# Block 1 of a three-block transformer kernel: another order of its gate products, head transposes and recurrence products, and a second bank for head outputs

## The chip, the cores and the metric

The kernel runs as one program on one core of a Trainium2 chip. The metric is device time in microseconds (us) of one execution, as the median of several runs. A core has a tensor engine (PE; its weight loads are listed apart as PEld), a vector engine (DVE), a scalar engine (ACT), a GpSimd engine (POOL) and a queue engine (SP) that issues the loads of the weight stream. Each engine works its own list of instructions strictly in order, and engines wait for each other by semaphores.

## The reference

256 tokens of width 1024 pass through one block of a first kind ("block 1") and two layers of a second kind. All is float32. Block 1 is a gated feed-forward, then a mixer, then another gated feed-forward. The change lies in the mixer:

```python
u = rms_norm(x, mix_norm) @ w_in
lru_x, lru_g, mq, mk, mv, cq = split(u)
xb = causal_depthwise_conv(lru_x)
r, i = sigmoid(xb_blocks @ a_w + a_b), sigmoid(xb_blocks @ x_w + x_b)
a = exp(-8 * r * softplus(-lam));  mult = sqrt(-expm1(2 * log_a))
h = associative_scan(a * h_prev + mult * i * xb)
y_lru = h * gelu(lru_g)
q, k, v = rms_norm(heads(mq)), rms_norm(heads(mk)), heads(mv)      # 4 heads of 64, causal, ALiBi
qc, kc  = rms_norm(heads(cq)), rms_norm(heads(mem_k))              # 4 heads of 64, over 256 memory rows
y_moba, y_mem = softmax(q k) v, softmax(qc kc) mem_v
x = x + concat(y_lru, y_moba, y_mem) @ w_out
```

## The kernel before

Every weight matrix comes in "units" of 128 x 2048 floats through a ring of three buffers (`raw`). ACT rounds a unit to its high part `hi` (`split_high`), DVE subtracts to get the low part `lo` (`split_low`, which also frees the ring place for SP's next load), and PE makes three products (hi by hi, hi by lo, lo by hi) for each step. All engines' lists are written out by hand; the order of the code is the order of execution.

The mixer of block 1 uses these units by name: `B1_QK` (two units, q and k heads), `B1_VC` (two units, v and the queries `cq` of the memory attention), `B1_LRU_G` (two units, the gate branch of the recurrence), `B1_OUT` (four units, the output projection). PE's results go to three rotating banks of PSUM, `work[:, f % 3, :]`, where f counts the "fills"; a fill may begin when the fill three before has been copied out (`bank_free`, on the semaphore `evac_done`). The other banks (`acc` 0 to 3 and `work` 3) hold scores and head outputs.

Before the change PE runs `rows` of QK and of VC; the eight small gate products of the recurrence (`lru_xb` by `a_w` and `x_w`, L1811); the transposes of the normalised heads q, k and mem_k through the rotating banks (`head_turn`, L1620); the scores of the first pair of heads (L1758); the transposes of mem_q. Then four turns p = 0 to 3, one for each pair of heads: half a unit of LRU_G (24 products), the transposes of the pair's probabilities (`turn`, L1768), the products with v of the pair before (`values`, L1776), and the scores of the pair after. Both tiles of head outputs that are alive share one bank (`acc` 3, by halves), and a new tile waits for the low part of the one before (`tile_lo`). Then come the values of the last pair, and the output projection in two halves: the first half takes the attention's part of the mixed rows (units OUT+0 and OUT+1), the second the recurrence's part, after `lrulo_ready`.

ACT copies results out of the banks, makes the sigmoids of the gates (L800), the scaled transposed heads `headT` (L806), the exponentials of the scores (`exps`, L731), the copies of the transposed probabilities (`copy_pT`, L738), the high parts of the head outputs (L743), and for the recurrence an Exp and a Tanh for each of four channel tiles (L821, L822), a Sqrt (L836) and a Gelu (L838). Between functions of different tables it loads a table (ACT_TABLE_LOAD). DVE normalises heads (`head_roots` sums squares and asks POOL for a power; `head_scaled` waits for it and scales), scores (`score`, L1171), divides by the sums (`normalise`, L1178 and L1182), makes the low parts of head outputs (L1191), and for the recurrence three products for each channel tile (L1292 to L1296), then one product over all, the scans (L1315), the product with the gate (L1318) and the low part of the result (L1321), for which PE's second half of the output projection waits. POOL raises variances to the power of minus one half (L562).

Of the kernel before, what the change touches and what calls it, by code (L numbers as in the profile page):

```python
# [80 lines left out]
F1_MEM, F1_LRU_X, F1_QK, F1_VC, F1_GATE, F1_FILLS = 0, 2, 4, 6, 8, 18  # L81
F1_LRU_G = (16, 17)
F1_HEADS = {"q": 12, "k": 13, "mem_k": 14, "mem_q": 15}
# [13 lines left out]
HEADS = {"q": 0, "k": 1, "mem_q": 2, "mem_k": 3}  # L97
FIRST_NSA = 2
# [124 lines left out]
def build(nc, stream, b1_params, l_params, post_in, x_in, mem1_in, mem2_in, pos_in, const_in, alibi_in, out):  # L223
    with ExitStack() as ctx:
# [162 lines left out]
        lrulo_ready, gelu_ready = sem("lrulo_ready"), sem("gelu_ready")  # L387

# [78 lines left out]
        def tile_bank(t):  # L467

            return acc[:, 3, T * (t % 2):T * (t % 2) + T]

# [133 lines left out]
        def _(act):  # L604
# [135 lines left out]
            def high_tile(sec, n, job):  # L740
                if job.tile_done:
                    act.wait_ge(values_done, sec.at(*PAIRS, n // 2 + 1))
                    nc.scalar.activation(tile_dst(sec, job.tile)[0], tile_bank(job.tile), ACT.Copy).then_inc(tile_hi, 1)  # L743
# [44 lines left out]
            split_high(sec, B1_VC + 2)  # L788
            split_high(sec, B1_VC + 3)
            for i in range(TT):  # L790
                bank = by_unit(sec, F1_VC + i, B1_VC + 1)
                nc.scalar.activation(v_sb[:, i, :, :].rearrange("p s n -> p (s n)"), bank[:, 0:T], ACT.Copy)
                nc.scalar.activation(heads1[:, i, 8:12, :].rearrange("p h d -> p (h d)"), bank[:, T:2 * T],
                                     ACT.Copy).then_inc(evac_done, 1)
# [8 lines left out]
            def head_out(name):  # L803

                kind = HEADS[name]
                nc.scalar.activation(pair(headT, kind), by_small(sec, F1_HEADS[name], S1_HEADS[name]), ACT.Copy,  # L806
                                     scale=b1p("g_heads")[:, kind:kind + 1]).then_inc(evac_done, 1)

            for name in ("q", "k", "mem_k"):
                head_out(name)  # L810
            act.wait_ge(lam_ready, 1)
            act.wait_ge(evac_done, F1_GATE + 2)
            jobs = jobs_of(sec)
            for p in range(len(jobs) // 2):
                for n in pair_of(p):
                    exps(sec, n, jobs[n])
                if p == 0:
                    head_out("mem_q")
                if p < LRU_TILES // 2:
                    for c in (2 * p, 2 * p + 1):  # L820
                        nc.scalar.activation(lru_a[:, c, :], lru_r[:, c, :], ACT.Exp, scale=lam_t[:, 5, c:c + 1])  # L821
                        nc.scalar.activation(lru_m[:, c, :], lru_r[:, c, :], ACT.Tanh, scale=lam_t[:, 6, c:c + 1]).then_inc(lru_a_ready, 1)  # L822
                g, q = divmod(p, 2)
# [7 lines left out]
                high_piece(sec, B1_OUT + g, UNIT // 2 * q, UNIT // 2 * (q + 1))  # L831
            for n in pair_of(p):
                high_tile(sec, n, jobs[n])
            split_high(sec, B1_OUT + 2)
# [3 lines left out]
            nc.scalar.activation(lru_g, lru_g, ACT.Gelu_apprx_tanh).then_inc(gelu_ready, 1)  # L838
            split_high(sec, B1_OUT + 3)
# [166 lines left out]
        def _(dve):  # L1006
# [180 lines left out]
            def low_tile(sec, job):  # L1187
                if job.tile_done:
                    dve.wait_ge(tile_hi, sec.at(*TILES, job.tile + 1))
                    high, low = tile_dst(sec, job.tile)  # L1190
                    nc.vector.tensor_tensor(low, tile_bank(job.tile), high.bitcast(F32), ALU.subtract).then_inc(tile_lo, 1)  # L1191
# [31 lines left out]
            def head_roots(first, n):  # L1223

                for i in range(TT):
                    part, square = heads1[:, i, first:first + n, :], squares[:, i, first:first + n, :]
                    ins = nc.vector.tensor_tensor(square, part, part, ALU.mult)
                step.link(ins)
                for i in range(TT):
                    ins = nc.vector.reduce_sum(sums[:, 16 * i + first:16 * i + first + n], squares[:, i, first:first + n, :], axis=AX_X)  # L1230
# [37 lines left out]
            head_roots(0, 8)  # L1268
            split_low(sec, B1_VC + 2)
            head_scaled(4, 12, 4)  # L1270
            head_scaled(5, 0, 8)
# [896 lines left out]
```

## Time and profile before

| | |
|---|---|
| median of 3 runs | 1806.16 us (1805.4 to 1807.96) |
| the profiled execution, its own time | 1801.17 us |
| its span, first to last instruction | 1799.0 us |
| mean granted clock of PE | 0.995 of full speed |
| PE busy | 1764.0 us, 98% of the span |
| the chain of work that ended last, PE's share of the span | 91% |
| DVE, ACT busy | 1090.3 us (61%), 920.8 us (51%) |
| block 1's mixer from the end of the QK products to PE's second half of the output projection | 230.5 to 291.7 us of the span |

The profile lists what each engine did, how long it stood idle before an instruction, and which engine's work ended that idle time. All times inside the span count from its first instruction. The profiled execution is 5.0 us shorter than the median of the three runs.

### The profile page before, as it was taken

The numbers are of one execution on the slowest core, as the hardware profiler recorded it, in microseconds if no ns is written. First come the engines' busy times: TensorE is split into PE (matmuls) and PEld (weight loads), VectorE is DVE, ScalarE is ACT, GpSimd is POOL, SyncE is SP. The second block draws the span as 40 slices with busy tenths as digits, with TensorE's granted clock in tenths as the row PEclk, the third lists the DMA queues.
The fourth block names the chain that finished last, engine by engine and source line by source line (L and its number), as shares of the span: only waits on it lengthen the run. The fifth ranks groups of instructions, "written<-read, shape, count | busy, mean of one in ns | idle before, by whom it ended". The sixth has DMA issues, their size and how long they took to land.

```text
span 1799.0 us, 31794 instructions
## 1 busy us (share of the span) xinstructions
PE 1764.0 (98%) x12924; PEld 1631.4 (91%) x12924; DVE 1090.3 (61%) x1457; ACT 920.8 (51%) x1218; POOL 36.3 (2%) x60
## 2 busy tenths in 40 slices
PE   8999999999999999999999999999999999999998
PEld 8999877999999998888899999999989888989997
DVE  6555776655565565666676555755574657676554
ACT  5344565544444345476755444544454566654433
POOL 0000220000000000000000000000000000000000
PEclk9999999999999999999999999999999999999999
DMA  7555523555565545443355555555545443446552
GB/s 307 197 189 193 179 98 137 211 188 199 193 214 202 191 164 195 172 164 138 139 187 179 189 193 202 185 209 188 202 176 177 179 164 98 161 155 216 202 187 94
DMA packets 46689, 324.34 MB, mean 180 GB/s; under 512 B 5392, under 2 KB 5648, under 8 KB 8464
## 3 DMA queue, kind: packets, MB, share of 16 engines
q1 hardware_dynamic: 44208, 315.81, 48.9%
q10 hardware_dynamic: 2400, 7.38, 1.1%
q8 instruction: 60, 0.98, 0.2%
q14 instruction: 21, 0.17, 0.0%
HBM read 322.12 MB, written 1.05 MB: 180 GB/s over the span
## 4 chain that ended last, share of the span: by engine, by line
PE 91%; ACT 4%; DVE 3%; issue 1%; DMA 0%; POOL 0%; ACTq 0%; DVEq 0%; POOLq 0%
PE work L1525 20%; PE work L1527 20%; PE work L1526 20%; PE acc L1527 7%; PE acc L1526 7%; PE acc L1525 7%; PE work L1579 4%; PE acc L1776 2%; DVE lo L1012 1%; PE acc L1758 1%; ACT hi L610 1%; ACT prob L731 1%; PE acc L1768 1%; PE work L1626 0%; PE acc L1635 0%
## 5 line engine op out<-in xcount | busy, mean ns | idle before, releaser
L1012 DVE TENSOR_TENSOR lo<-raw,hi 128x2048 fp32r<-128x2048 f32 x280 | 640.3, 2291 | 345.4 <-ACT hi L610 344.8
L1525 PE MATMUL work<-xT_hi,hi 128*128 128x256 f32 x2656 | 739.0, 278 | 6.9 <-DVE lo L1012 6.8
L1527 PE MATMUL work<-xT_hi,lo 128*128 128x256 f32 x2656 | 734.8, 277 | 0.0
L1526 PE MATMUL work<-xT_lo,hi 128*128 128x256 f32 x2656 | 734.8, 277 | 0.0
L610 ACT ACTIVATE hi<-raw 128x2048 fp32r<-128x2048 f32 x280 | 534.9, 1914 | 387.9 <-PE work L1527 360.8
L1525 PEld LDWEIGHTS work<-xT_hi,hi 128*128 128x128 f32 x2656 | 499.4, 188 | 16.5 <-ACT headT L721 6.1
L1526 PEld LDWEIGHTS work<-xT_lo,hi 128*128 128x128 f32 x2656 | 499.5, 188 | 2.5
L1527 PEld LDWEIGHTS work<-xT_hi,lo 128*128 128x128 f32 x2656 | 499.4, 188 | 0.0
L1527 PE MATMUL acc<-hi,hT_lo 128*128 128x512 f32 x480 | 189.1, 394 | 0.0
L1526 PE MATMUL acc<-lo,hT_hi 128*128 128x512 f32 x480 | 188.2, 392 | 0.0
L1525 PE MATMUL acc<-hi,hT_hi 128*128 128x512 f32 x480 | 186.8, 389 | 0.0
L673 ACT ACTIVATE hT_hi<-h_sb 128x512 fp32r<-128x512 f32 x60 | 38.0, 634 | 194.7 <-PE acc L1527 185.8
L1526 PEld LDWEIGHTS acc<-lo,hT_hi 128*128 128x128 f32 x480 | 90.1, 188 | 18.4
L1527 PEld LDWEIGHTS acc<-hi,hT_lo 128*128 128x128 f32 x480 | 90.2, 188 | 18.0
L1525 PEld LDWEIGHTS acc<-hi,hT_hi 128*128 128x128 f32 x480 | 90.1, 188 | 17.6
L1108 DVE TENSOR_TENSOR hT_lo<-h_sb,hT_hi 128x512 fp32r<-128x512 f32 x60 | 41.5, 692 | 100.3 <-ACT hT_hi L673 100.2
L1104 DVE TENSOR_TENSOR h_sb<-silu_a,work 128x512 f32<-128x512 f32 x66 | 45.3, 686 | 60.9 <-PE work L1527 60.9
L1096 DVE TENSOR_TENSOR silu_a<-work,norm_row 128x512 f32<-128x512 f32 x66 | 45.6, 691 | 48.1 <-PE work L1527 41.3
L562 POOL TENSOR_TENSOR rstd<-var,neg_half 128x1 f32<-128x1 f32 (+3 forms) x30 | 24.7, 823 | 1741.5 <-DVE var L1027 1399.1
L731 ACT ACTIVATE prob<-prob,soft 128x256 f32<-128x256 f32 (+2 forms) x128 | 53.2, 421 | 3.1 <-DVE soft L1171 3.0
L1525 PE MATMUL work<-br_hi,hi 128*128 128x256 f32 x176 | 49.7, 283 | 0.0
L1171 DVE CUSTOM_DVE_ANT_0 prob<-acc,const 128x128 f32<-128x128 f32 (+2 forms) x90 | 24.1, 316 | 41.9 <-issue 41.9
(278 smaller groups left out, 2036.0 us busy)
## 6 DMA issues: line engine op xcount, KB each, us to landing
raw<-stream SPq DMA_DIRECT2D x298, 1024.0 KB, 4.8
mem_in<-mem ACTq DMA_DIRECT2D x3, 1024.0 KB, 6.4
post<-post ACTq DMA_DIRECT2D x6, 512.0 KB, 3.8
x<-x SPq DMA_DIRECT2D x2, 512.0 KB, 4.4
out<-x SPq DMA_DIRECT2D x4, 256.0 KB, 2.1
alibi<-alibi ACTq DMA_DIRECT2D x1, 768.0 KB, 9.5
params<-l_params SPq DMA_DIRECT2D x2, 328.0 KB, 5.3
params<-b_params SPq DMA_DIRECT2D x1, 534.0 KB, 10.0
```

The lines of the kernel that those rows point to most:

```text
L610: nc.scalar.activation(hi[:, s, :], raw[:, s, :], ACT.Copy).then_inc(hi_ready, 1)
L673: nc.scalar.activation(hT_hi.rearrange("p f t -> p (f t)"), h_sb, ACT.Copy).then_inc(hThi_ready, 1)
L731: nc.scalar.activation(p, p, ACT.Exp, bias=soft[:, n % 2, 0, i:i + 1], scale=-1.0, accum_out=soft[:, n % 2, 1, i:i + 1]).then_inc(exp_read ...
L1012: nc.vector.tensor_tensor(lo[:, s, :], raw[:, s, :], hi[:, s, :].bitcast(F32), ALU.subtract).then_inc(lo_ready, 1)
L1096: nc.vector.tensor_tensor(silu_a.rearrange("p (c t) -> p c t", c=2), work[:, 0, :].rearrange("p (c t) -> p c t", c=2), norm_row.unsqueeze( ...
L1104: nc.vector.tensor_tensor(h_sb, silu_a, work[:, 1, :], ALU.mult).then_inc(h_ready, 1)
L1108: nc.vector.tensor_tensor(low.rearrange("p f t -> p (f t)"), h_sb, high.rearrange("p f t -> p (f t)").bitcast(F32), ALU.subtract).then_inc ...
L1525: nc.tensor.matmul(dst, a_hi, b_hi, start=start, stop=False)
L1526: nc.tensor.matmul(dst, a_hi, b_lo, start=False, stop=False)
L1527: return nc.tensor.matmul(dst, a_lo, b_hi, start=False, stop=stop)
L1579: last = nc.tensor.matmul(work[:, part, T * c:T * c + T], w[:, s, at:at + P], a[:, kt, :], start=(turn, c, kt) == (0, 0, 0), stop=(turn, c ...
L1776: return nc.tensor.matmul(y, job.v(kt), probT[0:r, n % 2, at:at + T - span], start=job.first and kt == 0, stop=job.last and kt == job.key_ ...
```

## The change

It touches block 1's mixer only; no arithmetic is added or left out.

- PE makes the eight gate products directly after the QK products, ahead of VC. The fills are renumbered (18 become 15).
- PE makes the VC products as unit 0, then row half 0 of unit 1, then the transposes of q, k and mem_k, then row half 1 of unit 1. These transposes go to the score banks `acc` 0 to 2, which have no `bank_free`; a semaphore of their own, `headT_ready`, tells that they are copied out.
- mem_q is transposed in turn p = 1 after the LRU_G half, not in turn 0 before it. The sums for mem_q (`head_roots(8, 4)`) move on DVE behind the probabilities of pair 0, and the scaling (`head_scaled(6, 8, 4)`) between scores and probabilities of pair 1.
- ACT makes the four Exp and Tanh pairs before the exponentials of pair 0, two of them before and two behind the high parts of the units LRU_G and the head copies. The copies of VC's results move behind them.
- DVE makes the recurrence products of channel tiles 0 and 1 between and behind the scalings of the heads, ahead of the low parts of LRU_G; of tile 2 in turn 1; of tile 3 in turn 2.
- ACT splits half units of OUT before it copies the transposed probabilities; Sqrt and Gelu stand ahead of the high part of OUT+2. On DVE the low parts of the head outputs and of OUT are reordered, and OUT+3's low part stands behind L1321's.
- Head outputs alternate between two banks (`acc` 3 and `work` 0), so a tile waits for the low part of the tile two before.

```diff
-F1_MEM, F1_LRU_X, F1_QK, F1_VC, F1_GATE, F1_FILLS = 0, 2, 4, 6, 8, 18
+F1_MEM, F1_LRU_X, F1_QK, F1_GATE, F1_VC, F1_MEMQ, F1_FILLS = 0, 2, 4, 6, 10, 12, 15
...
+        def tile_bank(sec, t):
+
+            if sec.layer is None:
+                return (acc[:, 3, 0:T], work[:, 0, 0:T])[t % 2]
             return acc[:, 3, T * (t % 2):T * (t % 2) + T]
+
+        def head_bank(name):
+
+            return acc[:, EARLY_HEADS.index(name), :] if name in EARLY_HEADS else work[:, F1_MEMQ % 3, :]
...
             act.wait_ge(lam_ready, 1)
             act.wait_ge(evac_done, F1_GATE + 2)
+            lru_exps(0)
+            lru_exps(1)
+            split_high(sec, B1_VC + 2)
+            split_high(sec, B1_VC + 3)
+            for name in EARLY_HEADS:
+                head_out(name)
+            lru_exps(2)
+            lru_exps(3)
+            for i in range(TT):
+                bank = by_unit(sec, F1_VC + i, B1_VC + 1)
...
+            head_scaled(4, 12, 4)
+            lru_product(0)
+            head_scaled(5, 0, 8)
+            lru_product(1)
             split_low(sec, B1_VC + 2)
-            head_scaled(4, 12, 4)
-            head_scaled(5, 0, 8)
             split_low(sec, B1_VC + 3)
-            dve.wait_ge(evac_done, F1_VC + 2)
-            head_roots(8, 4)
-            head_scaled(6, 8, 4)
...
+                if p == 1:
+                    head_scaled(6, 8, 4)
                 for n in pair_of(p):
                     normalise(sec, n, jobs[n])
...
+                if p == 0:
+                    dve.wait_ge(evac_done, F1_VC + 2)
+                    head_roots(8, 4, qmemT.rearrange("p a t -> p (a t)").rearrange("p (i h d) -> p i h d", i=TT, d=HD))
+                elif p == 1:
+                    lru_product(2)
+                elif p == 2:
+                    low_tile(sec, jobs[pair_of(0)[-1]])
+                    xi = lru_product(3)
+                else:
+                    low_tile(sec, jobs[pair_of(1)[-1]])
+                    out_low(2)
+                    out_low(3)
...
+            rows_unit(sec, B1_VC, F1_VC, 0)
+            parts_ready(sec, B1_VC + 1)
+            vc_half(0)
             pe.wait_ge(heads_ready, 2)
-            for name in ("q", "k", "mem_k"):
+            for name in EARLY_HEADS:
                 head_turn(name)
+            vc_half(1).then_inc(unit_used, 1)
             jobs = jobs_of(sec)
-            pe.wait_ge(evac_done, F1_HEADS["k"] + 1)
+            pe.wait_ge(headT_ready, 3)
             scores(sec, 0, jobs)
             for p in range(len(jobs) // 2):
-                if p == 0:
+                g, q = divmod(p, 2)
+                channels(sec, B1_LRU_G + g, F1_LRU_G[g], begin=8 * q, end=8 * q + 8)
+                if p == 1:
+                    bank_free(sec, F1_MEMQ)
                     pe.wait_ge(heads_ready, 3)
                     head_turn("mem_q")
```

On PE, between the last VC product and the scores of pair 0, the rows before are these (`lru_xb` marks the gate products, `heads_54` the head transposes, `headT` the scores):

```order
L1811 MATMUL work<-lru_xb,params 128x256 [waits evac_done,xb_ready]
L1811 MATMUL work<-lru_xb,params 128x256
L1811 MATMUL work<-lru_xb,params 128x256 [waits evac_done]
...
L1620 MATMUL work<-const,heads_54 128x128 [waits evac_done,heads_ready]
L1620 MATMUL work<-const,heads_54 128x128 x3
L1620 MATMUL work<-const,heads_54 128x128 [waits evac_done]
...
L1758 MATMUL acc<-headT 128x128 [waits evac_done]
```

And with the change, from the end of the QK products to the same scores:

```order
L1832 MATMUL work<-lru_xb,params 128x256 [waits evac_done,xb_ready]
...
L1546 MATMUL work<-hi,xT_hi 128x512 [waits evac_done,lo_ready]
...
L1842 MATMUL acc<-const,heads_54 128x128 [waits heads_ready]
L1842 MATMUL acc<-const,heads_54 128x128 x11
L1546 MATMUL work<-hi,xT_hi 128x512
...
L1779 MATMUL acc<-headT 128x128 [waits headT_ready]
```

The gate products stand ahead of all 48 VC products, and twelve VC products now lie between the head transposes and the scores that need their copies.

On ACT, around the first exponentials of scores, the rows before are these (`lru_a` and `lru_m` are the Exp and the Tanh of the recurrence):

```order
L806 ACTIVATE headT<-work,params 128x512 [waits small_ready] x3
L731 ACT_TABLE_LOAD [waits scored,evac_done]
L731 ACTIVATE prob,soft<-prob,soft 128x128 [waits lam_ready]
L731 ACTIVATE prob,soft<-prob,soft 128x256 [waits scored]
...
L806 ACTIVATE headT<-work,params 128x512 [waits small_ready]
L821 ACTIVATE lru_a<-lru_r,lam_t 128x256
L822 ACTIVATE lru_m<-lru_r,lam_t 128x256
```

With the change:

```order
L812 ACT_TABLE_LOAD [waits evac_done]
L812 ACTIVATE lru_a<-lru_r,lam_t 128x256 [waits lam_ready]
L813 ACTIVATE lru_m<-lru_r,lam_t 128x256
...
L617 ACTIVATE hi<-raw 128x2048 [waits landed2,unit_used]
L617 ACTIVATE hi<-raw 128x2048 [waits landed0,unit_used]
L807 ACTIVATE headT<-acc,params 128x512 [waits small_ready] x3
L812 ACTIVATE lru_a<-lru_r,lam_t 128x256
...
L827 ACTIVATE v_sb<-work 128x256 [waits unit_used]
L828 ACTIVATE heads_54<-work 128x256
L738 ACTIVATE prob,soft<-prob,soft 128x128 [waits scored]
```

The table load, which waited for the first score, stands ahead of the recurrence's functions, two unit splits and the head copies; the last rows ahead of the first exponential are now VC's copies.

On DVE, in turn p = 1 from the last score to the next turn, the rows before are these:

```order
L1178 RECIPROCAL soft<-soft 128x2 [waits exp_ready]
L1182 TENSOR_SCALAR prob<-prob,soft 128x128 [waits dve_step]
L1182 TENSOR_SCALAR prob<-prob,soft 128x256
...
L1292 TENSOR_TENSOR lru_xb<-lru_xb,lru_i 128x256
L1295 TENSOR_TENSOR lru_y<-lru_a 128x256 [waits lru_a_ready]
L1296 SCALAR_TENSOR_TENSOR lru_m<-lru_y,lru_m 128x256 [waits dve_step]
...
L1021 TENSOR_TENSOR lo<-raw,hi 128x1024 [waits hi_piece]
L1168 MEMSET soft 128x2 [waits qk_ready]
```

With the change:

```order
L1252 TENSOR_TENSOR heads_54<-heads_54,rstd 128x256 [waits pow_ready]
L1252 TENSOR_TENSOR heads_54<-heads_54,rstd 128x256
L1191 RECIPROCAL soft<-soft 128x2 [waits exp_ready]
L1195 TENSOR_SCALAR prob<-prob,soft 128x128 [waits dve_step]
L1195 TENSOR_SCALAR prob<-prob,soft 128x256
...
L1285 TENSOR_TENSOR lru_xb<-lru_xb,lru_i 128x256 [waits evac_done]
L1287 TENSOR_TENSOR lru_y<-lru_a 128x256 [waits lru_a_ready]
L1288 SCALAR_TENSOR_TENSOR lru_m<-lru_y,lru_m 128x256 [waits dve_step]
L1034 TENSOR_TENSOR lo<-raw,hi 128x1024 [waits hi_piece]
L1181 MEMSET soft 128x2 [waits qk_ready]
```

The scaling of mem_q, which waits for POOL, stands ahead of the pair's probabilities, and one channel tile of the recurrence is left in this turn where there were two.

## Rows read from the trace of the kernel before

**Rows 1.** The page's costliest groups: busy us, mean ns of one, idle before.

```profile
L1012 DVE TENSOR_TENSOR lo<-raw,hi 128x2048 fp32r<-128x2048 f32 x280 | 640.3, 2291 | 345.4 <-ACT hi L610 344.8
...
L610 ACT ACTIVATE hi<-raw 128x2048 fp32r<-128x2048 f32 x280 | 534.9, 1914 | 387.9 <-PE work L1527 360.8
```

**Rows 2.** Stretches of the mixer: length, each engine's busy time, granted clock, DMA.

```profile
230.50:241.50 11.00, 11.00 (x50) 9.03 (x49) 8.76 (x16) 4.81 (x4) 6.92 (x2) 1.00 0.56 191
273.60:278.40 4.80, 2.73 (x17) 1.27 (x16) 2.45 (x3) 2.31 (x4) 0.00 (x0) 0.85 0.01 2
278.40:291.70 13.30, 12.20 (x50) 9.65 (x49) 11.01 (x11) 10.80 (x9) 0.00 (x0) 0.93 0.47 161
```

**Rows 3.** PE in order of time: start, us, what [idle before <-releaser].

```profile
245.08 1.13 PE L1811 MATMUL work<-lru_xb,params 128*128 128x256 f32 x4 [0.71 <-ACT lru_r L800]
246.04 1.88 PE L1620 MATMUL work<-const,heads 128*128 128x128 f32 x12
248.42 0.93 PE L1758 MATMUL acc<-headT 64*128 64x128 f32 x8 [0.50 <-ACT headT L806]
...
253.06 0.55 PE L1768 MATMUL acc<-const,prob 128*128 128x128 f32 x3 [0.37 <-DVE prob L1182]
...
260.04 0.87 PE L1776 MATMUL acc<-probT,v_sb 128*64 128x256 f32 x8
260.84 1.13 PE L1758 MATMUL acc<-headT 64*128 64x256 f32 x8
...
267.66 0.48 PE L1758 MATMUL acc<-headT 64*128 64x256 f32 x1
...
273.58 1.08 PE L1776 MATMUL acc<-probT,memv 128*64 128x256 f32 x8
276.74 1.77 PE L1776 MATMUL acc<-probT,memv 128*64 128x256 f32 x8 [2.07 <-DVE mix_lo L1191]
...
291.71 0.47 PE L1525 MATMUL acc<-hi,mix_hi 128*128 128x512 f32 x1 [1.11 <-DVE mix_lo L1321]
```

**Rows 4.** ACT in order of time, the same columns.

```profile
230.68 1.09 ACT L721 ACTIVATE heads<-work 128x512 f32<-128x512 f32 x2 [3.58 <-PE work L1527]
...
244.18 1.57 ACT L800 ACTIVATE lru_r<-work,params 128x256 f32<-128x256 f32 x4
...
249.94 1.28 ACT L731 ACT_TABLE_LOAD   x1 [0.99 <-DVE soft L1171]
251.23 0.40 ACT L731 ACTIVATE prob<-prob,soft 128x128 f32<-128x128 f32 x1
...
270.02 0.52 ACT L731 ACTIVATE prob<-prob,soft 128x256 f32<-128x256 f32 x1
...
274.77 0.60 ACT L738 ACTIVATE probT<-acc 128x512 f32<-128x512 f32 x1 [2.19 <-PE acc L1776]
...
280.75 1.28 ACT L836 ACT_TABLE_LOAD   x1
```

**Rows 5.** DVE in order of time, the same columns.

```profile
243.25 0.75 DVE L1227 TENSOR_TENSOR squares<-heads 128x256 f32<-128x256 f32 x2
...
257.87 0.17 DVE L1178 RECIPROCAL soft<-soft 128x2 f32<-128x2 f32 x1 [0.23 <-ACT prob L731]
...
259.42 0.42 DVE L1292 TENSOR_TENSOR lru_xb<-lru_xb,lru_i 128x256 f32<-128x256 f32 x1
...
262.82 0.42 DVE L1171 CUSTOM_DVE_ANT_0 prob<-acc,const 128x256 f32<-128x256 f32 x1
...
268.83 0.42 DVE L1171 CUSTOM_DVE_ANT_0 prob<-acc,const 128x256 f32<-128x256 f32 x1 [1.15 <-issue]
```

**Rows 6.** POOL in order of time, the powers for the heads.

```profile
232.20 2.04 POOL L562 TENSOR_TENSOR rstd<-var,neg_half 128x8 f32<-128x8 f32 x1 [5.71 <-DVE var L1232]
234.92 4.87 POOL L562 TENSOR_TENSOR rstd<-var,neg_half 128x16 f32<-128x16 f32 x1 [0.68 <-DVE var L1232]
245.06 1.64 POOL L562 TENSOR_TENSOR rstd<-var,neg_half 128x8 f32<-128x8 f32 x1 [5.26 <-DVE var L1232]
```

More of the change, by code:

```diff
@@ L742, in high_tile @@
                     act.wait_ge(values_done, sec.at(*PAIRS, n // 2 + 1))
-                    nc.scalar.activation(tile_dst(sec, job.tile)[0], tile_bank(job.tile), ACT.Copy).then_inc(tile_hi, 1)
+                    nc.scalar.activation(tile_dst(sec, job.tile)[0], tile_bank(sec, job.tile), ACT.Copy).then_inc(tile_hi, 1)
             sec = Section()
@@ L787, in _ @@
                 copy_out(by_unit(sec, F1_QK + i, B1_QK + 1), heads1[:, i, 0:8, :].rearrange("p h d -> p (h d)"))
[L788 to L794, printed above, removed]
             for w in range(4):
@@ L816, in _ @@
                     exps(sec, n, jobs[n])
-                if p == 0:
+                g, q = divmod(p, 2)
+                high_piece(sec, B1_OUT + g, UNIT // 2 * q, UNIT // 2 * (q + 1))
+                if p == 1:
                     head_out("mem_q")
[L819 to L823, printed above, removed]
                 if q == 1:
@@ L1190, in low_tile @@
                     high, low = tile_dst(sec, job.tile)
-                    nc.vector.tensor_tensor(low, tile_bank(job.tile), high.bitcast(F32), ALU.subtract).then_inc(tile_lo, 1)
+                    nc.vector.tensor_tensor(low, tile_bank(sec, job.tile), high.bitcast(F32), ALU.subtract).then_inc(tile_lo, 1)
             sec = Section()
@@ L1221, in _, with head_roots @@
             pads = step.mark(nc.vector.memset(lru_in[:, :, 0:CONV_W - 1], 0.0))
-            def head_roots(first, n):
+            def head_roots(first, n, scratch=squares):
                 for i in range(TT):
-                    part, square = heads1[:, i, first:first + n, :], squares[:, i, first:first + n, :]
+                    part, square = heads1[:, i, first:first + n, :], scratch[:, i, 0:n, :]
                     ins = nc.vector.tensor_tensor(square, part, part, ALU.mult)
@@ L1774, in value @@
                 at = sum(T - job.span(k) for k in range(kt))
-                y = tile_bank(job.tile)[job.row:job.row + job.m, span:T]
+                y = tile_bank(sec, job.tile)[job.row:job.row + job.m, span:T]
                 return nc.tensor.matmul(y, job.v(kt), probT[0:r, n % 2, at:at + T - span],
@@ L1781, in values @@
                 pe.wait_ge(pT_copied, sec.at(*JOBS, b + 1))
-                if jobs[a].first and jobs[a].tile:
-                    pe.wait_ge(tile_lo, sec.at(*TILES, jobs[a].tile))
+                banks = 2 if sec.layer is None else 1
+                if jobs[a].first and jobs[a].tile >= banks:
+                    pe.wait_ge(tile_lo, sec.at(*TILES, jobs[a].tile + 1 - banks))
                 tiles = range(jobs[a].key_tiles)
@@ L1803, in _ @@
             rows(sec, B1_QK, F1_QK)
-            rows(sec, B1_VC, F1_VC)
             pe.wait_ge(xb_ready, 2)
@@ L1835, in _ @@
                     if p + 1 == 2:
-                        pe.wait_ge(evac_done, F1_HEADS["mem_q"] + 1)
+                        pe.wait_ge(evac_done, F1_MEMQ + 1)
                     scores(sec, p + 1, jobs)
```

71 lines of the change are left out of this document (37 added, 34 removed).

## The prediction

> **What bounds it now.** I read the stretches first. In the mixer PE is full while it makes the VC products (11.00 of 11.00 us), but between 273.6 and 278.4 it works 2.73 of 4.80 us, and behind that its granted clock falls: 0.85 there, 0.93 in the next stretch [rows 2]. These are shares of two levels, 1.2 and 2.4 GHz. The other engines are never full for long, so the mixer is a chain of handovers, and its end is PE's second half of the output projection at 291.71 [rows 3]. I therefore follow PE in order of time and look at what ended each idle time. Four places matter: the last gate products wait 0.71 for ACT's sigmoids, the first scores 0.50 for the head copies, the last values 2.07 for a low part that frees their bank, and the second half of the output projection 1.11 for the recurrence's low part [rows 3]. A fifth does not show as an idle time of PE's: ACT first loads a table when pair 0's scores are there (1.28 us from 249.94) [rows 4].
>
> I work out the change as a lead: how much earlier than now each of PE's steps starts. What PE does ahead of 230.5 is unchanged, so the lead there is zero. Behind the mixer the order is unchanged too, and the chain of work that ended last is PE's for 91% of the span, so the lead at 291.71 is what the kernel gains.
>
> **Scores of pair 0: lead 0.9.** The gate products go to 230.5. Each pair of them is four records, 1.13 us with the drain behind the last [rows 3], 0.97 in a row of such, so three pairs take until 233.4; the last waits for the first sigmoids: QK's copies end at 231.8 (230.68 + 1.09), the table load takes 1.28, two sigmoids 0.8 (four take 1.57) [rows 4], so it starts at 234.0 and ends near 235.0. PE idles 0.6 there, as it does 0.71 now: nothing gained by itself. Then three quarters of VC's 11.0 us [rows 2] bring PE to 243.3, twelve transposes take 1.5 (1.88 less a wait inside it [rows 3], my estimate) to 244.8, and the last quarter of VC ends at 247.5. Are the heads ready? DVE scales them when POOL's long power is done, 234.92 + 4.87 = 239.8 [rows 6], and is done by 241.1, 2.2 us before PE comes. ACT: eight sigmoids until 236.2 (twice 1.57 [rows 4]), a table load to 237.4, four recurrence functions near 0.4 each to 239.1, two unit splits of 1.9 [rows 1] to 242.9, three head copies to 245.7. So the copies are ready 1.8 us before PE wants them at 247.5, against 248.42 now. What hides the copies is that last quarter of VC. Uncovered they would cost about 0.9, 245.7 less 244.8. The low parts of LRU_G follow the recurrence's first products on DVE, twice 2.3 [rows 1] from 242.2, done by 246.9, before PE reads them at 248.4.
>
> **Probabilities of pair 0: lead 2.3.** DVE scores by 248.55. ACT makes two more pairs of recurrence functions until 247.3 and copies VC until 248.9. It starts the exponentials at 248.95, where now they start at 251.23, behind the load [rows 4]. The load itself has gone to a place with 1.8 us of slack. PE's turn starts at 253.06 now and ends with the second head's probabilities, so it ends 2.3 earlier; PE itself gets there by 251.8 at the latest (247.5 and the 4.64 from scores to turn, less 0.37 idle [rows 3]), earlier still as mem_q's transposes are out of it.
>
> **Pair 1: lead falls to 1.6.** Here the change adds a wait. `head_roots(8, 4)` runs behind pair 0's probabilities at about 251.5 and takes 1.8 (243.25 to POOL's start at 245.06 [rows 5, 6]). The power of that shape took 1.64 while DVE stood idle and 2.04 while DVE worked [rows 6]; DVE scores beside it now, so I take 2.04: 255.4. Scaling takes 0.8, and behind it on DVE stand pair 1's probabilities; PE's transposes of mem_q wait there too. From the reciprocal to PE's values of pair 0 it is 2.17 now (257.87 to 260.04 [rows 3, 5]), so 256.2 + 2.17 = 258.4, a lead of 1.6; with 1.64 it is 2.0.
>
> The Trainium skill has a rule on this place: in "SBUF — State Buffer", section "Who interferes with whom", a DVE instruction with two SBUF inputs contends with a POOL instruction that reads SBUF, one with at most one does not. DVE's scores read PSUM and SBUF, so by the page the power here would take the undisturbed time, and the lead would be 0.4 larger; the two rows agree with it in direction only.
>
> **Pair 2: lead 2.4.** DVE starts pair 2's scores at 262.82, two channel tiles and a half split behind its reciprocal at 257.87 [rows 5]. One tile, three instructions of 0.42 [rows 5], leaves: DVE is free at 256.2 + 4.95 - 1.26 = 259.9. PE's scores start at 260.84 - 1.6 = 259.25, and DVE follows PE's start by 1.17 (267.66 to 268.83, pair 3 [rows 3, 5]): 260.4, 2.4 earlier.
>
> **Pair 3: lead 3.1.** Scores of pair 3 start on DVE at 268.83 - 2.4 = 266.4, but now the exponentials wait until 270.02 for a half split on ACT [rows 4, 5]. That split moves ahead of the copies, where ACT waited for PE, so they start 0.45 behind DVE, at 266.9: lead 3.1. The values of pair 2 start at 273.58 - 3.1 = 270.5 [rows 3].
>
> **Values of pair 3: lead 3.85, then 4.7.** The bank of their own takes away the wait for the low part, not that for the copies: ACT starts these at 274.77 - 3.1 = 271.7 [rows 4] and needs 1.1, so PE starts at 272.9. It idles about 1.35 where it idled 2.07 [rows 3]. The values took 1.77 at the low clock against 0.87 for such a group at the high one [rows 3]. I take the high clock: they end at 273.75, where the output's first half now starts in the stretch from 278.4 [rows 2].
>
> **Output: lead 6.5.** Now the first half works 12.2 us in its stretch at a clock of 0.93 [rows 2]; at the full one I take VC's 11.0 for as many products [rows 2]: 284.75. The recurrence's tail is the same list of work now and then: Sqrt's table load, Sqrt, product, scans, product, one split of a unit, low part. Now it is 280.75 to 291.71, 10.96 us [rows 3, 4]. It starts behind the last high part, some 0.5 after the values end, at 274.25, so PE is released at 285.2. The tail is what ends last: 0.45 us of idle, and 291.71 - 285.2 = 6.5.
>
> The sum: 0.9 + 1.4 - 0.7 + 0.8 + 0.7 + 0.75 + 0.85 + 1.8 = 6.5 us. The profiled execution took 1801.17 (span 1799.0 and 2.17 around it), so 1794.7 for its like; the median stands 5.0 higher, so **1799.7**, or 0.36% less. Moved loads cost nothing: two low parts come up to 7.4 us later and with them two stream loads, but their units are split at 262 and later, and no row of this stretch shows an engine waiting for a landing.
>
> **Rivals.**
>
> *The clock falls anyway (0.15).* 1.35 us of idle may be enough. A fall behind 276.74 [rows 2, 3] cost the values 0.9 and the output's first half 1.2. Of 2.0 us on PE, 0.45 lie beside the tail, which starts 0.9 later itself: lead 5.0, 1801.2.
>
> *POOL becomes the wait (0.10).* The power for mem_q takes as long as the 4.87 row [rows 6]: 2.8 more in front of pair 1's probabilities, lead 3.7, 1802.5. Against it: that row has twice the columns.
>
> *The change does not reach the end (0.09).* The tail is one chain; if ACT, which splits two units between Gelu and the high part of the recurrence's result, comes late, PE waits there as it does now (1.11). Two more splits of 1.9 [rows 1] on the path leave 2.7: 1803.5, no difference a measurement can tell. Against it: the product with the gate and DVE's own split run beside them.
>
> *Slower (0.06).* DVE's `lru_product(0)` stands ahead of the scaling of q and k, and waits for ACT's first Exp and Tanh, hence for sigmoids, a table load and POOL's series for lambda. PE wants the heads at 243.3, 2.2 us after they are ready. From there each microsecond is PE's: even at 8.7 late, slower from 12.3. Only a chain on ACT twice as long would do that; each of its links has a row at its present price.
>
> On ACT's links the Trainium skill differs: "ScalarE: Activation LUTs", section "What ACT_TABLE_LOAD costs", gives a drain of 1.38 us on top of each load. By it the exponentials of pair 0 would start about 1 us later and the lead would be some 5.5. The rows show no such drain: the load's 1.28 us ended at 251.22 and the exponentials began at 251.23 [rows 4].
>
> **Chances and range.** A measurement here tells about 0.2%, 3.6 us. The forecast has 0.60. The clock's case counts as faster; POOL's as 0.06 faster and 0.04 same; the third as 0.07 same and 0.02 faster. Faster 0.83, same 0.11, slower 0.06. Range 1797.5 to 1802.8: above, POOL's case; below, a power of 1.64, the other short steps half a microsecond better each, and the spread of the runs (some 1.3 us either way).
>
> **What would show it.** Right: no table load between scores and exponentials of pair 0; pair 1's reciprocal behind the scaling of mem_q; PE idle near 1.3 us ahead of the last values with the clock at 1.00 behind it; the second half of the output near 285. Wrong: idle of PE before the head transposes or the first scores, a new wait for VC's copies ahead of LRU_G, or a clock below 1.00 from 271 to 277.

## The result, and the profile after

| | before | changed | changed / before |
|---|---|---|---|
| first comparison, median us | 1805.4 (5 runs) | 1795.6 (5 runs, 1792.0 to 1798.8) | 0.9946 [0.9928, 0.9964] |
| profiled execution, its own time | 1801.17 | 1798.84 | |
| its span | 1799.0 | 1796.7 | |
| the mixer in it | 230.48 to 291.71: 61.2 | 233.85 to 287.69: 53.8 | |

The forecast of 1799.7 was 4.1 us too high, and 1795.6 lies below its range. The two spans differ by 2.3 us only, the medians by 9.8. So the mixer must be read apart from the rest. "Mixer" means from here on: from PE's start on the first product behind QK to its start on the second half of the output projection.

In the changed kernel's trace everything lies later by 3.37 us before the mixer begins: ACT starts the QK copies at 234.05, before at 230.68 [rows 4]. Take 3.37 off each time below to lay it beside [rows 3 to 6]. PE in order of time (start, us, what, idle before and its releaser):

```profile
233.85 2.84 PE L1832 MATMUL work<-lru_xb,params 128*128 128x256 f32 x12
237.34 1.13 PE L1832 MATMUL work<-lru_xb,params 128*128 128x256 f32 x4 [0.65 <-ACT lru_r L800]
...
246.57 1.47 PE L1842 MATMUL acc<-const,heads 128*128 128x128 f32 x12
250.74 0.93 PE L1779 MATMUL acc<-headT 64*128 64x128 f32 x8
254.43 1.00 PE L1789 MATMUL acc<-const,prob 128*128 128x128 f32 x6
259.14 0.63 PE L1842 MATMUL work<-const,heads 128*128 128x128 f32 x4
260.85 0.87 PE L1797 MATMUL acc<-probT,v_sb 128*64 128x256 f32 x8
...
272.87 1.08 PE L1797 MATMUL acc<-probT,memv 128*64 128x256 f32 x8
275.20 1.08 PE L1797 MATMUL work<-probT,memv 128*64 128x256 f32 x8 [1.24 <-ACT probT L745]
276.21 0.50 PE L1546 MATMUL acc<-hi,mix_hi 128*128 128x512 f32 x1
...
287.69 0.47 PE L1546 MATMUL acc<-hi,mix_hi 128*128 128x512 f32 x1 [0.21 <-DVE mix_lo L1341]
```

The head transposes (246.57) lie inside VC now. No idle time is left ahead of the scores (250.74) or of the transposed probabilities (254.43); before they waited 0.50 and 0.37 [rows 3]. The last values wait 1.24 instead of 2.07, for the copies and no longer for a low part. ACT, DVE and POOL in the same execution:

```profile
234.05 1.09 ACT L728 ACTIVATE heads<-work 128x512 f32<-128x512 f32 x2 [3.57 <-PE work L1548]
...
239.50 1.28 ACT L812 ACT_TABLE_LOAD   x1
...
252.19 0.40 ACT L738 ACTIVATE prob<-prob,soft 128x128 f32<-128x128 f32 x1
...
276.33 0.39 ACT L750 ACTIVATE mix_hi<-work 128x256 fp32r<-128x256 f32 x1 [0.91 <-PE work L1797]
276.73 1.28 ACT L848 ACT_TABLE_LOAD   x1
```

```profile
258.23 0.76 DVE L1252 TENSOR_TENSOR heads<-heads,rstd 128x256 f32<-128x256 f32 x2 [0.63 <-POOL rstd L569]
258.91 0.16 DVE L1191 RECIPROCAL soft<-soft 128x2 f32<-128x2 f32 x1
...
262.82 0.42 DVE L1184 CUSTOM_DVE_ANT_0 prob<-acc,const 128x256 f32<-128x256 f32 x1 [0.25 <-issue]
```

```profile
235.56 2.04 POOL L569 TENSOR_TENSOR rstd<-var,neg_half 128x8 f32<-128x8 f32 x1 [5.70 <-DVE var L1245]
238.28 3.01 POOL L569 TENSOR_TENSOR rstd<-var,neg_half 128x16 f32<-128x16 f32 x1 [0.67 <-DVE var L1245]
256.56 1.64 POOL L569 TENSOR_TENSOR rstd<-var,neg_half 128x8 f32<-128x8 f32 x1 [15.27 <-DVE var L1245]
```

The table load stands at 239.50, far ahead of the first exponential (252.19). The power for mem_q took 1.64, and DVE waited 0.63 for it; the long one took 3.01 where it was 4.87 [rows 6]. Two stretches of the same execution (columns as in [rows 2]), the last values with the output's beginning, and the rest of the output's first half:

```profile
274.00:278.80 4.80, 3.60 (x19) 2.65 (x20) 1.68 (x3) 3.81 (x6) 0.00 (x0) 1.00 0.56 205
278.80:287.70 8.90, 8.69 (x39) 6.80 (x38) 8.45 (x10) 7.37 (x7) 0.00 (x0) 1.00 0.11 19
```

The granted clock is 1.00 where before it was 0.85 and 0.93 [rows 2].

### The profile page after: what moved, and what is told of

It reads as the page before. It is cut to its first block, busy times and chain, and to the rows that moved or that the text cites. A ratio compares the mean times of both kernels' runs of the same rounds, so it can differ in the third digit from the quotient of the medians.

```text
span 1796.7 us, 31792 instructions
## 1 busy us (share of the span) xinstructions
PE 1766.0 (98%) x12924; PEld 1634.6 (91%) x12924; DVE 1089.8 (61%) x1457; ACT 921.3 (51%) x1218; POOL 34.4 (2%) x60
## 3 DMA queue, kind: packets, MB, share of 16 engines
HBM read 322.12 MB, written 1.05 MB: 180 GB/s over the span
## 4 chain that ended last, share of the span: by engine, by line
PE 93%; ACT 3%; DVE 2%; issue 1%; POOL 0%; DMA 0%; ACTq 0%; DVEq 0%; POOLq 0%
PE work L1546 21%; PE work L1548 20%; PE work L1547 20%; PE acc L1548 7%; PE acc L1547 7%; PE acc L1546 7%; PE work L1600 4%; PE acc L1797 1%; PE acc L1779 1%; DVE lo L1025 1%; ACT hi L617 1%; PE acc L1789 1%; ACT prob L738 1%; PE work L1647 0%; PE acc L1656 0%
## 5 line engine op out<-in xcount | busy, mean ns | idle before, releaser
L1547 PE MATMUL work<-br_lo,hi 128*128 128x256 f32 x176 | 49.3, 280 | 0.0
```

Source lines behind the costliest of these rows:

```text
L1547: nc.tensor.matmul(dst, a_hi, b_lo, start=False, stop=False)
```

## The experiments

Theory A: the change is worth what the mixer becomes shorter (some 7 us), and the rest of a span scatters by itself. Theory B: the change also shortens what stands behind the mixer, so that all of the 9.8 us are its own. All profiles and times together, with the rest worked out as span less mixer:

| kernel | mixer from, to | mixer | span | rest | median us (runs) | ratio to before |
|---|---|---|---|---|---|---|
| before | 230.48, 291.71 | 61.2 | 1799.0 | 1737.8 | 1805.4 (5) | |
| r1_before_again | 234.03, 294.57 | 60.5 | 1805.5 | 1745.0 | 1802.96 (12) | 0.9996 [0.9984, 1.0008] |
| r11_before_third | 230.46, 291.36 | 60.9 | 1802.3 | 1741.4 | 1804.47 (1) | |
| changed | 233.85, 287.69 | 53.8 | 1796.7 | 1742.9 | 1795.6 (5) | 0.9946 [0.9928, 0.9964] |
| r2_after_again | 229.82, 283.65 | 53.8 | 1796.0 | 1742.2 | 1798.4 (12) | 0.9969 [0.9954, 0.9983] |
| r9_after_third | 234.26, 288.11 | 53.9 | 1797.9 | 1744.1 | 1795.87 (7) | 0.9956 [0.9940, 0.9972] |
| r3_one_bank | 229.84, 284.48 | 54.6 | 1790.4 | 1735.8 | 1797.8 (10) | 0.9977 [0.9963, 0.9992] |
| r4_recurrence_back | 229.87, 288.34 | 58.5 | 1803.3 | 1744.8 | 1803.4 (10) | 0.9985 [0.9969, 1.0001] |
| r5_memq_behind | 234.17, 287.97 | 53.8 | 1800.4 | 1746.6 | 1796.57 (6) | 0.9947 [0.9933, 0.9961] |
| r6_pow_twice | 230.52, 287.58 | 57.1 | 1798.7 | 1741.6 | 1799.61 (4) | 0.9960 [0.9944, 0.9976] |
| r7_gates_alone | 233.93, 297.53 | 63.6 | 1806.4 | 1742.8 | 1807.1 (10) | 1.0006 [0.9995, 1.0017] |
| r8_before_fill | 229.61, 291.34 | 61.7 | 1803.9 | 1742.2 | 1807.97 (10) | 1.0016 [1.0005, 1.0028] |
| r10_heads_behind | 229.63, 286.71 | 57.1 | 1799.7 | 1742.6 | 1797.65 (10) | 0.9973 [0.9961, 0.9986] |

The first four runs shared runs of before with a median of 1804.7, r5 to r8 of 1804.8, r9 to r11 of 1803.34. Each of these three groups ran on one chip, another one for each group.

**r1_before_again, r2_after_again, r9_after_third, r11_before_third** (no edit).

> The kernel before, unchanged, once more, as the measure of what executions differ by. The mixer is the stretch from the end of the QK products to PE's second half of the output projection: 61.2 us in the profile of before, 53.8 in that of the changed kernel, so 7.4 less, while the whole kernel became 9.8 less by its medians. Theory A (the mixer is all): 2.4 of the 9.8 is difference between executions in parts that the change doesn't touch. It expects a ratio of 1.000 within 0.0015, a mixer of 61.2 within 0.4, and a rest (span less mixer, 1737.7 before, 1742.9 after) that scatters by 3 us or more from one profiled execution to the next of the same kernel. Theory B (spill): the change also shortens what lies behind the mixer by 2 to 3 us in every execution. It expects the rest of the kernel before to be steady within 1.5 us.

> The changed kernel, unchanged, once more. Theory A: mixer 53.8 within 0.4 again, a rest within the scatter of the kernel before, so a ratio near 1 - 7.4/1805 = 0.9959, within 0.0015. Theory B: a ratio of 0.9945 or lower again, and a rest 2 to 3 us shorter than before's.

> The changed kernel once more, nothing edited. If the gain is the mixer's alone (61.2 or 60.5 before, 53.8 after, so 6.7 to 7.4 us) and the rest scatters from execution to execution, the medians differ by 6 to 8.5 us, the ratio lies at 0.9955 to 0.9965, and the profile's mixer is 53.8 with whatever rest. Rival: the 9.8 us of the first comparison are the change's own, and the ratio is at most 0.9948.

> The kernel before once more, one profile. Of its two profiles one showed the granted clock at half behind the idle time ahead of the last values (mixer 61.24), one did not (60.54). Either of the two is expected, 60.5 or 61.2; a third value would say that more than this differs between executions within the mixer.

The changed mixer comes out at 53.8 or 53.9 three times. The rest goes from 1737.8 to 1745.0 for the kernel before and from 1742.2 to 1744.1 for the changed one: the change doesn't shorten it, and the last section shows what its scatter goes with. The medians differ by 9.8, 6.3 and 7.5 us. r2's interval (0.9954 to 0.9983) leaves out theory B's 0.9945, and that of the first comparison, from five runs each, holds theory A's 0.9959 too. That is theory A. The kernel before has three mixers, 61.2, 60.5 and 60.9: r1's lies outside the 61.2 within 0.4 that its expectation named, and r11's is the third value that its expectation speaks of. The last values and the second half of the output tell why. First r1, then r11:

```profile
280.28 1.08 PE L1776 MATMUL acc<-probT,memv 128*64 128x256 f32 x8 [2.07 <-DVE mix_lo L1191]
294.57 0.47 PE L1525 MATMUL acc<-hi,mix_hi 128*128 128x512 f32 x1 [2.00 <-DVE mix_lo L1321]
```

```profile
276.72 1.45 PE L1776 MATMUL acc<-probT,memv 128*64 128x256 f32 x8 [2.07 <-DVE mix_lo L1191]
291.36 0.47 PE L1525 MATMUL acc<-hi,mix_hi 128*128 128x512 f32 x1 [0.62 <-DVE mix_lo L1321]
```

The idle time ahead of the last values is 2.07 each time, but these then take 1.08, 1.45 or 1.77 [rows 3], as the granted clock stays up (1.00 from 276 to 283 in r1) or falls in them (0.66 from 276 to 281 in r11). A fall there delays the end by 0.4 to 0.7 and no more. That is what the values themselves take longer (0.37 and 0.69), for the recurrence's tail starts behind them and ends last either way: with the clock up, PE only waits longer for it (2.00).

**r3_one_bank** (changed kernel, one bank for head outputs again).

```diff
-            if sec.layer is None:
-                return (acc[:, 3, 0:T], work[:, 0, 0:T])[t % 2]
...
-                banks = 2 if sec.layer is None else 1
+                banks = 1
```

> The changed kernel with both head output tiles in one bank again, so that the last values wait for the low part of the tile before. Theory A by the trace of the changed kernel: the copies let PE start the last values at 275.20, the low part there ends at 275.87, so the idle time ahead of them grows from 1.24 to about 2.05 us and the mixer by 0.8. If the idle time is what lets the clock fall, the granted clock falls behind it as in the kernel before, the values take 1.7 for 1.1 and the mixer grows by 1.6 to 2.0 in all. Rival: the bank is worth nothing, because the recurrence's tail ends last; then the mixer grows by less than 0.4.

The last values wait again as before, and the mixer is longer by 0.8 (54.6 against 53.8). PE's row, then a stretch behind it, in which the clock stayed up:

```profile
272.00 1.08 PE L1795 MATMUL acc<-probT,memv 128*64 128x256 f32 x8 [2.07 <-DVE mix_lo L1202]
```

```profile
274.00:285.00 11.00, 10.80 (x47) 8.57 (x47) 8.95 (x10) 9.44 (x8) 0.00 (x0) 1.00 0.14 45
```

So, with the clock up in both, the second bank is worth 0.8.

**r4_recurrence_back** (changed kernel, the recurrence's functions on ACT and products on DVE back in their turns).

```diff
-            lru_exps(0)
-            lru_exps(1)
...
-            lru_product(0)
             head_scaled(5, 0, 8)
-            lru_product(1)
...
+                    lru_product(0)
+                    lru_product(1)
```

> The changed kernel with the recurrence's Exp and Tanh pairs and its products back in turns 0 and 1, as before the change; gate products, head transposes and banks stay changed. Theory A, by the terms of the prediction: the table load is back between the first scores and their exponentials (1.3 us), and turn 1 has two channel tiles in front of pair 2's scores again (0.8), so the mixer grows by 2 to 2.5. Rival: the lead comes from the head transposes and banks alone; then the mixer grows by less than 0.7.

The mixer is longer by 4.65, and the median by 5.0 (1803.4 against r2's 1798.4, which shared the same runs of before). DVE in r4, then in r2; r4's mixer starts 0.05 later:

```profile
250.41 0.17 DVE L1190 RECIPROCAL soft<-soft 128x2 f32<-128x2 f32 x1 [1.33 <-ACT prob L738]
...
253.60 0.42 DVE L1284 TENSOR_TENSOR lru_xb<-lru_xb,lru_i 128x256 f32<-128x256 f32 x1
...
256.99 0.75 DVE L1251 TENSOR_TENSOR heads<-heads,rstd 128x256 f32<-128x256 f32 x2
...
263.48 0.42 DVE L1183 CUSTOM_DVE_ANT_0 prob<-acc,const 128x256 f32<-128x256 f32 x1
```

```profile
249.17 0.17 DVE L1191 RECIPROCAL soft<-soft 128x2 f32<-128x2 f32 x1
...
254.20 0.76 DVE L1252 TENSOR_TENSOR heads<-heads,rstd 128x256 f32<-128x256 f32 x2 [0.63 <-POOL rstd L569]
...
258.78 0.42 DVE L1184 CUSTOM_DVE_ANT_0 prob<-acc,const 128x256 f32<-128x256 f32 x1 [0.24 <-issue]
```

The delay builds in three steps: 1.2 at pair 0's reciprocals (the table load is back between scores and exponentials), 2.7 at the scaling of mem_q (six products from 253.60 stand ahead of pair 1's scores), 4.65 at pair 2's scores (six products ahead of these, where the changed kernel has three, and among them a wait of 1.01 for ACT's Tanh), and stays 4.65 to the end. Both kinds of move counted in full; the expectation had only part of them on the path.

**r5_memq_behind** (changed kernel; mem_q's scaling behind pair 1's probabilities, its transposes behind pair 1's turn).

```diff
                 if p == 1:
-                    head_scaled(6, 8, 4)
                 for n in pair_of(p):
                     normalise(sec, n, jobs[n])
+                if p == 1:
+                    head_scaled(6, 8, 4)
...
+                turn(sec, p, jobs)
                 if p == 1:
                     bank_free(sec, F1_MEMQ)
                     pe.wait_ge(heads_ready, 3)
                     head_turn("mem_q")
-                turn(sec, p, jobs)
```

> The changed kernel with mem_q's scaling behind pair 1's probabilities and its transposes behind pair 1's turn. If the wait for POOL's power (0.63 us of DVE's time) and the 0.76 of scaling are still what pair 1's probabilities wait for, the mixer (first gate product to PE's second half of the output) shrinks from 53.8 by 0.3 to 1.0 us. Rival: the chain from pair 0's values to pair 2's scores holds it, and the mixer stays within 0.2 us of 53.8, or grows because mem_q's transposes now come late for the memory scores. In the time itself either is within 0.06% of the changed kernel.

The rival held: 53.8. Pair 1's probabilities come 0.6 earlier, but now PE waits 0.21 for mem_q's heads, ahead of the values of pair 0:

```profile
260.52 0.63 PE L1842 MATMUL work<-const,heads 128*128 128x128 f32 x4 [0.21 <-DVE heads L1252]
```

Taking the wait away from one chain gained nothing, since the chain of mem_q to pair 2's scores is as long. With the same mixer as the changed kernel's, these runs gave a ratio of 0.9947, where r2 gave 0.9969: that much differs between samples.

**r6_pow_twice** (changed kernel; POOL computes mem_q's power twice).

```diff
+                if k == 2:
+                    pool.wait_ge(pow_asked, sec.at(*POWS, 7))
+                    nc.gpsimd.tensor_tensor(place(half_rstd_twice), place(var), place(neg_half), ALU.pow)
```

> The changed kernel with POOL's power for mem_q computed twice, the one that is used behind the other, so 1.64 us more of POOL's time there. If pair 1 hangs on POOL, as the prediction's step says (power, scaling, probabilities), DVE waits 2.3 us where it waits 0.63 and the mixer grows by 1.5 to 1.7 from 53.8. Rival: the slack behind pair 1 (DVE's low split and the recurrence's product ahead of pair 2's scores) takes it up, and the mixer grows by under 0.5.

PE waits 1.53 where it waited for nothing, and behind that the clock falls, which neither theory had:

```profile
257.42 0.63 PE L1846 MATMUL work<-const,heads 128*128 128x128 f32 x4 [1.53 <-DVE heads L1256]
```

```profile
259.20:262.60 3.40, 3.40 (x16) 1.88 (x16) 1.62 (x3) 1.21 (x4) 0.00 (x0) 0.50 0.00 0
```

mem_q's transposes start 26.9 us into the mixer (257.42 less 230.52) instead of 25.3 (259.14 less 233.85), 1.6 later, so POOL's 1.64 counts in full: the power for mem_q is on the path. Behind that the mixer grew by 1.6 more, to 3.2 in all, with 3.4 us at half the clock.

**r7_gates_alone** (the kernel before, with only the gate products and ACT's list around them moved ahead of VC).

```diff
-F1_MEM, F1_LRU_X, F1_QK, F1_VC, F1_GATE, F1_FILLS = 0, 2, 4, 6, 8, 18
+F1_MEM, F1_LRU_X, F1_QK, F1_GATE, F1_VC, F1_FILLS = 0, 2, 4, 6, 10, 18
...
-            rows(sec, B1_VC, F1_VC)
             pe.wait_ge(xb_ready, 2)
...
+            rows(sec, B1_VC, F1_VC)
```

> The kernel before with one part of the change alone: the gate products go ahead of VC; heads, recurrence products and banks stay. The prediction's theory: that part gains nothing by itself, since PE idles 0.6 behind the third pair as it did 0.7, and the last scores wait for heads whose copies now stand behind VC's: mixer within 0.6 us of 60.5 to 61.2, time within 0.1% of before. Rival: the sigmoids' table load and the gates are out of the chain by this alone, and the mixer shrinks by 1.5 us or more.

Wrong on both sides: the mixer is 63.6, longer by 2.4 to 3.1. VC's copies now come late, so mem_q's sums and power do, and its transposes still stand in turn 0. PE waits there, and the next 6.8 us pass at half the clock, so the 2.4 to 3.1 are the late copies and the fall together:

```profile
255.14 1.11 PE L1620 MATMUL work<-const,heads 128*128 128x128 f32 x4 [2.22 <-DVE heads L1239]
```

```profile
254.20:261.00 6.80, 5.86 (x28) 5.86 (x28) 4.66 (x22) 5.32 (x14) 0.09 (x1) 0.50 0.01 2
```

**r8_before_fill** (the kernel before, with products of no use ahead of the last values).

```diff
+            keep_clock(14)
             values(sec, p, jobs)
```

> The kernel before with 14 128x128 products of no use ahead of the last values, where PE idled 2.07 us and the granted clock fell behind it in one of two profiles. If the fall is worth 0.7 (61.24 against 60.54 in the profile without one), the mixer comes to 60.3 to 60.6 with the clock at 1.00, and the time is 0.0 to 0.1% below before. Rival, the prediction's term: values and output gain 0.9 and 0.85, mixer 59.5 or less.

The filler was too long. It took 3.39 us (28 records) where PE had idled 2.07, so the last values start 1.2 later than in r1, counted from the mixer's start (47.4 and 46.25), and the mixer is longer than r1's by the same 1.2:

```profile
273.72 3.39 PE L1626 MATMUL work<-const 128*128 128x128 f32 x28
...
277.04 1.08 PE L1776 MATMUL acc<-probT,memv 128*64 128x256 f32 x8
291.34 0.55 PE L1525 MATMUL acc<-hi,mix_hi 128*128 128x512 f32 x1 [2.01 <-DVE mix_lo L1321]
```

With the values and the output's first half at the high clock, PE waits 2.01 for the tail. The median is 3.2 above that of before, more than the mixer explains; in the profile the clock fell behind that wait as well, which is a part of it at most.

```profile
292.00:296.00 4.00, 4.00 (x13) 3.13 (x13) 1.60 (x1) 0.00 (x0) 0.00 (x0) 0.62 0.81 297
```

So this run does not measure what a clock that stays up gives back, since the filler delays the values itself. r1, where the clock stayed up unaided, shows 0.7, and not the 0.9 and 0.85 of this run's rival.

**r10_heads_behind** (changed kernel, the head transposes behind all of VC).

```diff
             vc_half(0)
+            vc_half(1).then_inc(unit_used, 1)
             pe.wait_ge(heads_ready, 2)
             for name in EARLY_HEADS:
                 head_turn(name)
-            vc_half(1).then_inc(unit_used, 1)
```

> The changed kernel with the head transposes behind the whole of VC, so that no product covers their copies. By the prediction's term the uncovered copies cost 0.9 us, and the mixer comes to 54.7 to 55.0. Rival: on ACT two pairs of recurrence functions (1.6 us) and VC's copies (1.1) stand between the head copies and pair 0's exponentials, and come off their place of 1.8 us of slack: then the exponentials start some 2.8 us later, and the mixer comes to 56 to 57.

PE waits in two places, and the clock falls behind the second:

```profile
247.63 0.93 PE L1779 MATMUL acc<-headT 64*128 64x128 f32 x8 [1.06 <-ACT headT L807]
249.76 0.39 PE L1546 MATMUL work<-xT_hi,hi 128*128 128x256 f32 x1 [1.21 <-ACT heads L828]
```

```profile
250.60:254.00 3.40, 3.40 (x19) 3.40 (x18) 2.63 (x10) 2.33 (x8) 0.00 (x0) 0.50 0.02 5
```

The uncovered copies cost 1.06 at the scores, near the term's 0.9. But ACT's next work is late as well: the exponentials start 20.5 us into the mixer (250.11 less 229.63), against 18.3 in the changed kernel (252.19 less 233.85), 2.1 later. That is the rival's mechanism, at 2.1 instead of 2.8. With 1.1 more behind it, where the clock fell, the mixer grew by 3.2.

## Why the prediction missed, point by point

The miss of 4.1 us has three parts: 0.9 in the sum (7.4 instead of 6.5), 0.8 in what it was taken from (1806.16, a median of three runs; the comparison's own was 1805.4), and 2.4 by which the first comparison's difference of 9.8 exceeds the mixer's 7.4. Only the first is about the change. For the third, r2 and r9 gave 6.3 and 7.5, so it is scatter of the samples; the 1.3 us that the range allowed for it ("the spread of the runs"), taken from three runs, was the second step that failed. The changed kernel's runs of the first comparison alone go from 1792.0 to 1798.8; r2's median of 1798.4 would have lain within the range, r9's 1795.87 would not. With the 0.9 in the sum the lower end of the range would have been 1796.6, still above 1795.6, so it was the allowance for scatter that put the result outside.

The leads, worked out from the rows of after (less 3.37) and of before (the first line is an idle time of PE's):

| step | forecast | measured |
|---|---|---|
| last gates wait | 0.6 | 0.65 |
| scores of pair 0 | 0.9 | 1.05 (250.74 against 248.42) |
| first exponential | 2.3 | 2.4 (252.19 against 251.23) |
| values of pair 0 | 1.6 | 2.6 (260.85 against 260.04) |
| DVE's scores of pair 2 | 2.4 | 3.4 (262.82 against 262.82) |
| values of pair 2 | 3.1 | 4.1 (272.87 against 273.58) |
| values of pair 3 | 3.85 | 4.9 (275.20 against 276.74) |
| second half of the output | 6.5 | 7.4 (287.69 against 291.71) |

- **Scores, probabilities of pair 0: right.** The last quarter of VC covers the copies as argued, and r10 shows what hangs on it: 2.1, not the 0.9 that the text gave for a lost cover, since the exponentials behind them on ACT had the same cover.
- **Pair 1, "lead falls to 1.6": the step that failed.** The mechanism was right: DVE waits 0.63 for POOL, and r6 shows the power on the path. The size was not. I took 2.04 for the power, and it took 1.64; it was asked for 0.1 earlier than estimated, the scaling took 0.7 instead of 0.8, and from the reciprocal to the values it was 1.94 instead of 2.17 (258.91 to 260.85). Together that is 0.9 to 1.0, and every later step carries it.
- **Pairs 2 and 3, values, output: right in size, with one row misread.** From pair 0's values on the leads grow by 4.8, where the forecast had 4.9. r3 shows 0.8 for the bank, as the text had it. The 0.87 for the last values was read from a group on `v_sb`; [rows 3] have 1.08 for one on `memv` (273.58), and the last values, which read `memv`, took 1.08. So the high clock gave them 0.7, not 0.85. r4 shows what most of the whole lead is made of: with the recurrence's functions and products back in the turns, 4.65 of the 7.4 are gone, 2.7 of them by pair 0's values and 1.9 behind.
- **The clock: right that it stays up**, with an idle time of 1.24. That the shorter idle time keeps it up is not shown: behind 2.07 it stayed up too in r1, r3 and r7. Of the fall before, only 0.4 to 0.7 reached the end, and one of three profiles had none: without it the change is worth 6.7 (60.5 less 53.8).
- **The tail binds: right.** From Sqrt's table load to PE's release it takes 10.96 as before (276.73 to 287.69), and PE idles 0.21 there, forecast 0.45.
- **The rivals.** The clock did not fall, the change reached the end, and nothing became slower. POOL is a wait, but a short one (0.63); in r6 1.64 more of it moved the path in full, so the rival named the right place.

The last 1.8 of the lead arise between the last values and the tail, as the prediction had it ("some 0.5 after the values end"). Before, ACT split a unit between the last high part and Sqrt's table load at 280.75:

```profile
278.83 1.90 ACT L610 ACTIVATE hi<-raw 128x2048 fp32r<-128x2048 f32 x1
```

With the change the load starts at 276.73, right behind the high part at 276.33. No run undoes this part alone, so the 1.8 is read from the rows and not shown by an experiment.

The Trainium skill's rule in "SBUF — State Buffer", section "Who interferes with whom", would have given the better number for the power: beside DVE's scores, which read PSUM and SBUF and so by the rule do not contend with POOL, it took 1.64. The rows also give the size of the delay, which the price of 2.04 needed. They are a low split of DVE's before, POOL's long power in r7, and its power for mem_q in r4:

```profile
234.75 2.28 DVE L1012 TENSOR_TENSOR lo<-raw,hi 128x2048 fp32r<-128x2048 f32 x1
```

```profile
238.38 2.90 POOL L562 TENSOR_TENSOR rstd<-var,neg_half 128x16 f32<-128x16 f32 x1 [0.68 <-DVE var L1232]
```

```profile
253.77 1.74 POOL L569 TENSOR_TENSOR rstd<-var,neg_half 128x8 f32<-128x8 f32 x1 [16.44 <-DVE var L1244]
```

In r7 DVE does nothing beside the long power, and it takes 2.90. Before, it began at 234.92, with 2.11 of the split still to run, and took 4.87, or 1.97 more. The 2.04 of [rows 6] began with 0.51 left of a product of squares and is 0.40 above 1.64; r4's 1.74 began with 0.24 left of a product from 253.60 and is 0.10 above. So in these rows POOL waited for the one instruction with two SBUF inputs that DVE had in hand, less 0.11 to 0.14. DVE's further products beside the power in r4 did not slow it, and took their usual 0.42. This is read from the traces; no run varied the neighbour alone.

## What to carry to other kernels

Follow a lead step by step to the end, as here: it shows at once which single wait was mis-sized, and a wait on another engine should be priced by what runs beside its start, not by whether its neighbour works. Before a range is set, work out the scatter from more than three runs, and compare the changed stretch itself in the traces, since 7 us of difference in the rest can hide or double a gain of 7. Moving one producer ahead can cost more than it brings (r7) unless what it pushes back is moved as well.

## What the hardware showed unasked

**PE's pace has two values in the first feed-forward**, at the full clock in both and for both kernels, with the same list of instructions. The same stretch in the changed kernel's profile, then in r2's:

```profile
60.00:100.00 40.00, 40.00 (x297) 37.99 (x296) 21.98 (x15) 16.04 (x13) 0.00 (x0) 1.00 0.55 189
```

```profile
60.00:100.00 40.00, 40.00 (x306) 38.03 (x305) 22.50 (x15) 16.04 (x12) 0.00 (x0) 1.00 0.52 184
```

PE is full in both, but makes 297 or 306 products in 40 us, and the mixer starts near 234 or near 230 accordingly, five times of thirteen near 234. That is 4 us of the scatter. Its cause was not found.

**An idle time of a given length does not settle the clock.** Behind 2.07 us of idle it fell in two profiles of before and stayed up in r1, r3 and r7; behind 1.53 it fell in r6, behind 1.45 and 1.39 in r4 it did not, behind 1.21 in r10 it did. Outside the mixer it is the same: near 680 of the span PE waits 3.3 us for a low part in every profile compared, behind which the clock fell in that of before (0.97 from 660 to 720) and stayed at 1.00 in r3.

**Pace and clock together account for most of the rest's scatter**, by comparing profiles and not by an experiment. Of the eight profiles whose mixer starts near 230, the rest is 1735.8 us at a mean granted clock over the span of 0.998 (r3), 1737.8 at 0.995 (before), 1741.4 to 1742.2 at 0.993 or 0.994 (r2, r6, r8, r11), and 1742.6 and 1744.8 at 0.992 (r10, r4). Of those near 234 it is some 3 to 5 us longer at the same clock: 1742.9 and 1742.8 at 0.995 (changed, r7), 1745.0 and 1746.6 at 0.994 (r1, r5). Kernels of before and changed ones lie among each other. r9's 1744.1 at 0.996 stands out; in it products of 128x256 start 0.118 us apart again near 715, where r2's start 0.113 apart.
